# Two-layer hybrid attention block with experts: the output projection taken by tiles of its inner dimension, values projected as columns, the bias stored already shifted

## The chip, the cores and the metric

One core of one Trainium2 chip runs the whole program. The metric is the device time of one execution in microseconds. The kernel before took 1543.55 us, the median of three runs from 1542.72 to 1544.74.

## The reference

The input is 256 tokens of 1024 channels, ahead of which 16 meta tokens are set: 272 tokens in all, in fp32. Two layers follow one another. What matters of a layer is this:

```
h = rmsnorm(h_res, g_mix[l])
z = h @ w_in[l]                                # 1024 -> 1792
qa, ka, va, qb, kb, vb, uc = split(z)          # 512, 128, 128, 256, 256, 256, 256
qa, ka, qb, kb = head-wise rmsnorm with gains
o_a = sliding_window_attention(...)            # 8 q heads of 64, 2 kv heads, window 128, sinks, bias
o_b = diff_attention(...)                      # 4 heads: softmax of 2 halves, p0 - lam * p1, causal, bias,
                                               # then an rmsnorm of each head's output
o_c = multiscale_pool(uc)                      # trailing means of 2, 4, 8, 16 minus the token, a linear map
mix = concat(o_a, o_b, o_c)                    # 512 + 256 + 256 = 1024
h_res = h_res + mix @ w_out[l]                 # the output projection, 1024 x 1024
h = rmsnorm(h_res, g_ffn[l])
f = swiglu (layer 0)  or  top-2-of-8 expert swiglu (layer 1)
h_res = h_res + f
```

The bias of a score depends on the distance of query and key alone (32 buckets, 12 heads). The output drops the meta tokens.

## The kernel before

**Layout.** Activations are held transposed: X and H are 128 x 8 x 272, channels on the partitions in eight k-tiles, tokens along the free axis. The tokens are cut in three tiles, META (16), REAL0 (128) and REAL1 (128). Products with weights are exact to more than one pass: each weight is split in a high part that is rounded (written as fp32r) and a low part that is the rest, the activation likewise, and three products are summed, high x high, low x high, high x low. The weights come in chunks of 1 MB (2048 columns of 128 partitions), each of two units of 1024 columns. ScalarE (`round_unit`, L1249) or GpSimd (L1937) rounds a unit into `t_hi`, VectorE (`split_unit`, L1514) or GpSimd (L1877) subtracts that into `t_lo`. Each of the two has four slots, used in the order of the units. The raw chunks lie in a ring of seven slots (`TRUNK_RING`), which SyncE's queue fills in the order of `CHUNKS` (L692): seven chunks of `w_in`, four of `w_out`, then gate and up in turn, and down. A slot is filled again when the two units that lay in it are split (`unit_split`). The expert part after layer 1 uses the same ring lengthened to fourteen slots; it runs eight experts in a loop.

**Banks.** Eight PSUM banks; `plan_banks` gives each product job its bank in program order, six in rotation for most jobs, two for head outputs and mean squares. A job waits until the job six places before it is drained.

**Order of the work.** Each engine's instructions are written out in one order, which is also its queue. In a layer, `project` runs the names of `PROJECTIONS` in order. Query and key jobs are columns: 8 k-tiles x 3 products give 128 outputs x 272 tokens; ScalarE squares them, TensorE takes the mean over a head behind the next job (`head_square`, L856), VectorE takes a reciprocal and scales out of the bank (`normalise`, L1553 and L1556; four pieces of 32 partitions for kb). Values are rows: tokens on the partitions, 256 columns (L833 to L835), in three token tiles, two jobs a chunk; the chunk of ka and va is multiplied whole. ScalarE copies them to `v_all`.

**Bias.** TensorE makes a row of 399 values a head (L816), VectorE masks it (L1577), GpSimd's queue stores it to DRAM and loads it back as `bias_rev`, 128 partitions each one element further on (L1883, L1885), and twelve products with the matrix `flip` (L946) turn the partitions round; ScalarE and VectorE copy these to `bias`.

**Attention.** `unit_steps(l)` lists steps: in step n, TensorE makes the scores of unit n (a head of a query tile; group A, then group B, 36 units in layer 0, 24 in layer 1), turns the probabilities of unit n-3 and multiplies those of unit n-4 with the values. VectorE adds the bias and takes the minimum of the scores (L1634), closes the sums of a group A tile (L1640, L1671, L1672, L1678) and for group B mixes the two probabilities of unit n-2 (L1651, L1653, L1657). A tile's heads are turned (L923) seven steps after its last scores, rounded by ScalarE (L1374) and split by VectorE (L1697) into `mix_hi` and `mix_lo`. In the first four steps `keep_warm` adds two products that nobody reads (L961). GpSimd zeroes padding when ka0 is done, then, when uc1 is drained, does the pooling and rounds and splits the first four units of `w_out`.

**Output projection.** A chunk of `w_out` holds all rows and 256 columns. Ahead of the last turning of heads TensorE runs k-tiles 0, 1, 2, 3, 6, 7 of four output columns (`early_outputs`); behind it k-tiles 4 and 5 of these and all eight of the other four columns. ScalarE and VectorE round and split the last four units of `w_out` in between, and the first two gate units, at d = 1, 3 and 5. VectorE adds each column to X (L1707), ScalarE squares it, TensorE sums the mean square (L793).

## Time and profile before

| | us |
|---|---|
| median of three runs | 1543.55 |
| the profiled execution | 1542.9 |
| its span | 1541.3 |
| PE busy, share of the span | 1462.1, 95% |
| DVE busy | 1191.0, 77% |
| ACT busy | 1009.8, 66% |
| POOL busy | 76.8, 5% |
| layer 0, projections, from the first product to uc1's last | 23.8 to 83.3 |
| layer 0, attention and output projection | 83.3 to 186.3 |
| layer 1, projections | 398.8 to 455.8 |
| layer 1, attention and output projection | 455.8 to 537.5 |
| experts | from about 556 |

PE, DVE, ACT, POOL and SP are TensorE, VectorE, ScalarE, GpSimd and SyncE. Busy time of PE counts a product from its start to a modelled end, and products overlap, so a stretch that is busy all through is not one in which the engine is at its peak; the distance between two starts is what a product costs. PEclk is the granted TensorE clock as a share of 2.4 GHz; its other level is 1.2 GHz. "[0.64 <-DVE arena L1556]" behind an instruction says that its engine was idle for 0.64 us ahead of it and what ended that.

### The profile page before, as it was taken

Reading aid. Unit: us, or ns where it says so; the run is one execution under the profiler, and the core shown is the slowest. Engines: PE = TensorE matmul, PEld = TensorE weight load, DVE = VectorE, ACT = ScalarE, POOL = GpSimd, SP = SyncE. Lnnn points to the kernel's source line nnn. Section 1 sums busy time; section 2 is a strip of 40 time slices with the busy share of each in tenths; the row PEclk is TensorE's granted clock in tenths of the full one; section 3 lists DMA queues with packets and bytes.
Section 4 is the critical chain, followed back from the end, with each engine's and each line's share of the span. In section 5 each row is a group of like instructions: output and inputs, shape, how many; then the busy total and the mean of one; then the engine's idle time right before and its main releaser. Section 6 shows DMA issues by size and latency. Waiting matters only on the chain.

```text
span 1541.3 us, 23158 instructions
## 1 busy us (share of the span) xinstructions
PE 1462.1 (95%) x7932; PEld 1255.7 (81%) x7932; DVE 1191.0 (77%) x1491; ACT 1009.8 (66%) x1339; POOL 76.8 (5%) x96
## 2 busy tenths in 40 slices
PE   6998899999898889999999999999999999999994
PEld 5987799999886878878878878878878887887883
DVE  5757455544657389988989899988998899889994
ACT  4346344443445267778777878778778777787773
POOL 0150000000114010000000000000000000000001
PEclk9998999999999999999999999999999999999997
DMA  9420495555421299999999999999999999999942
GB/s 314 159 77 1 133 346 165 176 168 177 136 83 56 75 377 396 391 365 387 375 360 394 366 361 393 377 359 383 377 362 378 379 374 368 385 367 368 387 170 97
DMA packets 213257, 437.76 MB, mean 284 GB/s; under 512 B 6912, under 2 KB 63416, under 8 KB 213192
## 3 DMA queue, kind: packets, MB, share of 16 engines
q1 hardware_dynamic: 206544, 412.18, 74.6%
q0 software_dynamic: 6096, 23.19, 3.9%
q10 hardware_dynamic: 552, 1.53, 0.3%
q8 instruction: 40, 0.66, 0.2%
q14 instruction: 25, 0.20, 0.0%
HBM read 420.60 MB, written 16.27 MB: 283 GB/s over the span
## 4 chain that ended last, share of the span: by engine, by line
PE 87%; DVE 6%; issue 3%; ACT 2%; DMA 1%; POOL 0%; POOLq 0%; DVEq 0%; SPq 0%; ACTq 0%
PE bank L1158 13%; PE bank L1156 13%; PE bank L1157 13%; PE bank L1183 6%; PE bank L1185 6%; PE bank L1184 6%; PE bank L762 5%; PE bank L760 5%; PE bank L761 5%; PE bank L1168 1%; PE bank L907 1%; PE bank L983 1%; PE bank L986 1%; PE bank L985 1%; PE bank L870 1%
## 5 line engine op out<-in xcount | busy, mean ns | idle before, releaser
L1745 DVE TENSOR_TENSOR w_lo<-ring,w_hi 128x1024 fp32r<-128x1024 f32 x672 | 798.6, 1220 | 97.4 <-ACT w_hi L1421 82.9
L1421 ACT CAST w_hi<-ring 128x1024 fp32r<-128x1024 f32 x672 | 699.5, 1053 | 172.6 <-PE bank L1158 94.6
L1156 PE MATMUL bank<-w_hi,te_hi 128*128 128x512 f32 x896 | 353.4, 394 | 1.7 <-DVE arena L1792 1.7
L1158 PE MATMUL bank<-w_hi,te_lo 128*128 128x512 f32 x896 | 350.0, 391 | 0.0
L1157 PE MATMUL bank<-w_lo,te_hi 128*128 128x512 f32 x896 | 349.0, 389 | 0.0
L1514 DVE TENSOR_TENSOR t_lo<-ring,t_hi 128x1024 fp32r<-128x1024 f32 (+1 forms) x103 | 121.8, 1201 | 106.5 <-ACT t_hi L1249 106.5
L1156 PEld LDWEIGHTS bank<-w_hi,te_hi 128*128 128x128 f32 x896 | 168.3, 188 | 35.6 <-issue 1.8
L1158 PEld LDWEIGHTS bank<-w_hi,te_lo 128*128 128x128 f32 x896 | 168.2, 188 | 35.7
L1157 PEld LDWEIGHTS bank<-w_lo,te_hi 128*128 128x128 f32 x896 | 168.4, 188 | 34.2
L1183 PE MATMUL bank<-w_hi,hid_hi 128*128 128x512 f32 x448 | 179.2, 400 | 2.3 <-DVE hid_lo L1841 2.3
L1185 PE MATMUL bank<-w_hi,hid_lo 128*128 128x512 f32 x448 | 176.9, 395 | 0.0
L1184 PE MATMUL bank<-w_lo,hid_hi 128*128 128x512 f32 x448 | 176.7, 394 | 0.0
L1249 ACT CAST t_hi<-ring 128x1024 fp32r<-128x1024 f32 x104 | 105.1, 1031 | 69.0 <-PE bank L762 69.0
L762 PE MATMUL bank<-h_lo,t_hi 128*128 128x272 f32 (+1 forms) x504 | 145.5, 289 | 0.0
L1183 PEld LDWEIGHTS bank<-w_hi,hid_hi 128*128 128x128 f32 x448 | 84.4, 188 | 24.2 <-DVE w_lo L1745 5.0
L1185 PEld LDWEIGHTS bank<-w_hi,hid_lo 128*128 128x128 f32 x448 | 84.4, 188 | 19.8
L1184 PEld LDWEIGHTS bank<-w_lo,hid_hi 128*128 128x128 f32 x448 | 84.6, 189 | 18.7
L761 PE MATMUL bank<-h_hi_ffn,t_lo 128*128 128x272 f32 x344 | 99.2, 288 | 0.0
L760 PE MATMUL bank<-h_hi_ffn,t_hi 128*128 128x272 f32 x344 | 98.5, 286 | 0.0
L762 PEld LDWEIGHTS bank<-h_lo,t_hi 128*128 128x128 f32 x504 | 94.8, 188 | 0.0
L760 PEld LDWEIGHTS bank<-h_hi_ffn,t_hi 128*128 128x128 f32 x344 | 65.2, 189 | 0.0
L761 PEld LDWEIGHTS bank<-h_hi_ffn,t_lo 128*128 128x128 f32 x344 | 64.6, 188 | 0.0
(225 smaller groups left out, 1791.5 us busy)
## 6 DMA issues: line engine op xcount, KB each, us to landing
ring<-in_w_exp_gate SPq DMA_DIRECT2D x112, 1024.0 KB, 6.9
ring<-in_w_exp_up SPq DMA_DIRECT2D x112, 1024.0 KB, 7.3
ring<-in_w_exp_down SPq DMA_DIRECT2D x112, 1024.0 KB, 7.1
ring<-in_w_in SPq DMA_DIRECT2D x14, 1024.0 KB, 8.9
ring<-in_w_ffn_gate SPq DMA_DIRECT2D x11, 1024.0 KB, 5.4
ring<-in_w_ffn_up SPq DMA_DIRECT2D x11, 1024.0 KB, 5.3
x_scratch<-work POOLq DMA_DIRECT2D x2, 4352.0 KB, 21.7
ring<-in_w_out SPq DMA_DIRECT2D x8, 1024.0 KB, 5.9
```

Of the source, the lines that this page charges most:

```text
L760: pe.matmul(o[:, t0:T], w_h[:, m, cols], hi[:, k, t0:T], start=first and k == k0, stop=False)
L761: pe.matmul(o[:, t0:T], w_l[:, m, cols], hi[:, k, t0:T], start=False, stop=False)
L762: ins = pe.matmul(o[:, t0:T], w_h[:, m, cols], lo[:, k, t0:T], start=False, stop=last and k == k1 - 1)
L1156: pe.matmul(o[:, :], te_hi[:, k, :], hi[:, cols], start=k == 0, stop=False)
L1157: pe.matmul(o[:, :], te_hi[:, k, :], lo[:, cols], start=False, stop=False)
L1158: ins = pe.matmul(o[:, :], te_lo[:, k, :], hi[:, cols], start=False, stop=k == KT - 1)
L1183: pe.matmul(o[:, :], h_hi, hi[:, cols], start=s == 0 and q == 0, stop=False)
L1184: pe.matmul(o[:, :], h_hi, lo[:, cols], start=False, stop=False)
L1185: ins = pe.matmul(o[:, :], h_lo, hi[:, cols], start=False, stop=last)
L1421: nc.scalar.copy(w_hi[:, n % SLOTS, :], unit_weights(n)).then_inc(unit_rounded, 1)
L1514: V.tensor_tensor(t_lo[:, n % SLOTS, 0:w], trunk_weights(n), t_hi[:, n % SLOTS, 0:w].bitcast(F32), ALU.subtract).then_inc(unit_split, 1)
L1745: V.tensor_tensor(w_lo[:, n % SLOTS, :], unit_weights(n), w_hi[:, n % SLOTS, :].bitcast(F32), ALU.subtract).then_inc(unit_split, 1)
```

## The change

- va and vb are projected as columns (va0, vb0, vb1), like queries; ScalarE copies them to `v_cols`, TensorE turns the three token tiles with fp32 transposes behind the next job (`transpose_values`), ScalarE copies these to `v_all`. The job va1 is gone.
- The bias rows are stored 32 times over, and four loads of 32 partitions each read them back already turned; `flip`, its products and the copies are gone.
- `keep_warm` is gone.
- A chunk of `w_out` now holds two k-tiles and all columns; the chunks are fetched in the order of k-tiles 0 1, 2 3, 6 7, 4 5. GpSimd rounds and splits all eight units of a layer: the high parts lie in `t_hi` and `t_lo`, the low parts in place in the ring. Four are prepared ahead of the pooling, four behind it. A ring slot of these four chunks is filled again only when the last output column is complete.
- The products of k-tiles 0 to 3 (group A's) are jobs `part`, one output column in each of the eight steps that follow the last turning of group A's heads; VectorE adds each to X a step later. Behind the last turning stand the jobs `mix` with k-tiles 6, 7, 4, 5 for all eight columns.
- VectorE splits the first two gate units at the start of `norm`, and ScalarE rounds them behind the second square.

```diff
-PROJECTIONS = ["qa0", "qa1", "qa2", "qa3", "ka0", "va0", "va1", "qb0", "qb1", "kb0", "kb1", "vb0", "vb1", "uc0",
-               "uc1"]
+PROJECTIONS = ["qa0", "qa1", "qa2", "qa3", "ka0", "va0", "qb0", "qb1", "kb0", "kb1", "vb0", "vb1", "uc0", "uc1"]
-EARLY_OUT = 4
-EARLY_K, LATE_K = [0, 1, 2, 3, 6, 7], [4, 5]
+OUT_PAIRS = [0, 1, 3, 2]
+EARLY_K, LATE_K = [0, 1, 2, 3], [6, 7, 4, 5]
+def early_column(l, n):
+    last = max(m for m, _, _, _, _, _, tr in unit_steps(l) if tr and tr[0] == "A")
+    return n - last - 1 if 0 <= n - last - 1 < KT else None
...
+        def out_unit(l, i):
+            n = OUT_UNITS[l][i]
+            at = (n % 2) * UNIT
+            return (t_hi if i < SLOTS else t_lo)[:, n % SLOTS, :], low_in_place[:, (n // 2) % TRUNK_RING, at:at + UNIT]
...
             for n, chunk in enumerate(CHUNKS):
-                if n >= TRUNK_RING:
+                if n >= TRUNK_RING and CHUNKS[n - TRUNK_RING][0] == "out":
+                    full(sp, ("mix", CHUNKS[n - TRUNK_RING][1], KT - 1))
+                elif n >= TRUNK_RING:
                     sp.wait_ge(unit_split, 2 * (n - TRUNK_RING) + 2)
...
-                    elif n < TRUNK_RING:
+                    elif n < TRUNK_RING - OUT_CHUNKS:
                         sp.wait_ge(unit_split, N_TRUNK + 2 * (n - TRUNK_RING) + 2)
-                    elif n == TRUNK_RING:
+                    elif n == TRUNK_RING - OUT_CHUNKS:
                         full(sp, ("mix", DEPTH - 1, KT - 1))
...
+            def transpose_values(l, name):
+                key = ("vt", l, name)
+                o = open_job(key)
+                drained(pe, ("z", l, name))
+                for kt in (META, REAL0, REAL1):
+                    t0 = TOKENS[kt][0]
+                    ins = pe.transpose(o[:, kt * P:(kt + 1) * P], v_cols[:, VALUES.index(name), t0:t0 + P], ident)
+                close(ins, key)
...
-                    for h in range(N_BIAS):
-                        key = ("bias", h)
-                        o = open_job(key)
-                        close(pe.matmul(o[:, 0:T], const("flip"), bias_rev[:, h, :], start=True, stop=True), key)
...
+                def out_products(key, ks):
+                    o = open_job(key)
+                    d, t0 = key[2], first_token(l)
                     for k in ks:
+                        i = (EARLY_K + LATE_K).index(k)
+                        pe.wait_ge(unit_split, OUT_UNITS[l][i] + 1)
+                        w_h, w_l = out_unit(l, i)
+                        cols = slice(d * P, (d + 1) * P)
+                        pe.matmul(o[:, t0:T], w_h[:, cols], mix_hi[:, k, t0:T], start=k == ks[0], stop=False)
+                        pe.matmul(o[:, t0:T], w_l[:, cols], mix_hi[:, k, t0:T], start=False, stop=False)
+                        ins = pe.matmul(o[:, t0:T], w_h[:, cols], mix_lo[:, k, t0:T], start=False,
+                                        stop=k == ks[-1])
...
-                    if tr == groups(l)[-1]:
-                        early_outputs()
                     if tr:
                         transpose_heads(l, tr)
+                    d = early_column(l, n)
...
+                    if d is not None:
+                        out_products(("part", l, d), EARLY_K)
                 for group in groups(l):
                     drained(pe, ("ot", l, group))
...
                 for d in range(KT):
+                    out_products(("mix", l, d), LATE_K)
...
+            def rows_of_values(l, name):
+                o = full(act, ("vt", l, name))
+                at = P * VALUES.index(name)
+                act.wait_ge(zeros_set, l + 1)
+                nc.scalar.copy(v_all[0:N_META, META, at:at + P], o[0:N_META, 0:P])
+                drain(nc.scalar.copy(v_all[:, REAL0:REAL1 + 1, at:at + P],
+                                     o[:, P:3 * P].rearrange("p (t n) -> p t n", t=2)), ("vt", l, name))
...
+                if split and which:
+                    for i in range(2):
+                        dve.wait_ge(*trunk_unit_free(n + i))
+                        split_unit(n + i)
                 drained(dve, ("ms", l, which))
...
+                    if early_column(l, n - 1) is not None:
+                        residual(l, "part", early_column(l, n - 1))
                     if c and c[0] == "B":
...
-            pool.wait_ge(bias_loaded, 16)
+            full(pool, ("z", 0, "qa1"))
+            pool.dma_start(dist_dram, dist[0:N_BIAS, :].unsqueeze(1).to_broadcast([N_BIAS, QUARTER, N_DIST])).then_inc(
+                dist_stored, 16)
+            def out_units(l, which):
+                for i in which:
+                    n = OUT_UNITS[l][i]
+                    pool.wait_ge(ring_full[(n // 2) % TRUNK_RING], 16 * (n // 2 // TRUNK_RING + 1))
+                    hi, lo = out_unit(l, i)
+                    G.tensor_copy(hi, trunk_weights(n)).then_inc(unit_rounded, 1)
+                    pool.wait_ge(unit_rounded, n + 1)
+                    G.tensor_tensor(lo, trunk_weights(n), hi.bitcast(F32), ALU.subtract).then_inc(unit_split, 1)
...
                 G.memset(probs_t[:, :, META * P:META * P + P], 0.0).then_inc(zeros_set, 1)
+                if l == 0:
+                    pool.wait_ge(dist_stored, 16)
+                    for p0 in range(0, P, QUARTER):
+                        pool.dma_start(bias[p0:p0 + QUARTER, :, :],
+                                       bass.AP(tensor=dist_dram.tensor, offset=P - 1 - p0,
+                                               ap=[[N_DIST - 1, QUARTER], [QUARTER * N_DIST, N_BIAS],
+                                                   [1, T]])).then_inc(bias_loaded, 16)
                 drained(pool, ("z", l, "uc1"))
+                out_units(l, range(SLOTS))
...
+                out_units(l, range(SLOTS, 2 * SLOTS))
```

## Rows read from the trace of the kernel before

**Rows 1.** The page, part 1: busy time, share of the span, instructions.

```profile
PE 1462.1 (95%) x7932; PEld 1255.7 (81%) x7932; DVE 1191.0 (77%) x1491; ACT 1009.8 (66%) x1339; POOL 76.8 (5%) x96
```

**Rows 2.** Waits of SyncE's DMA queue, 560 to 1540 us: total, times, longest.

```profile
SPq L714 <- DVE w_lo L1745: 741.1, 320, 8.8
```

**Rows 3.** Windows: length, busy us of each engine, PEclk, DMA share, GB/s.

```profile
83.27:89.69 6.42, 6.42 (x31) 5.32 (x29) 2.21 (x5) 4.00 (x11) 5.24 (x12) 1.00 0.00 0
89.69:118.21 28.52, 25.62 (x171) 22.54 (x170) 19.16 (x85) 12.71 (x51) 16.43 (x13) 0.94 0.24 74
129.73:151.61 21.88, 16.06 (x92) 12.87 (x91) 15.17 (x58) 14.68 (x46) 0.00 (x0) 0.88 0.00 1
151.61:186.30 34.69, 31.30 (x212) 29.43 (x211) 13.04 (x22) 9.79 (x17) 1.37 (x2) 0.93 0.29 91
458.27:479.63 21.36, 18.49 (x126) 16.32 (x127) 14.60 (x55) 9.06 (x32) 20.11 (x18) 1.00 0.15 51
491.96:505.37 13.41, 8.56 (x49) 7.76 (x47) 8.30 (x29) 6.83 (x22) 0.00 (x0) 0.73 0.01 2
505.37:537.45 32.08, 28.55 (x214) 27.20 (x214) 10.54 (x20) 7.80 (x15) 0.00 (x0) 0.95 0.22 69
```

**Rows 4.** Windows of two projection jobs of layer 0, PE alone.

```profile
37.22:40.43 3.21, 3.21 (x27) 1.00 0.04 12
45.06:50.82 5.76, 5.76 (x51) 1.00 0.96 319
```

**Rows 5.** Timeline of DVE in the projections of layer 0.

```profile
68.33 1.85 DVE L1553 RECIPROCAL rstd<-rstd 128x272 f32<-128x272 f32 x1
70.22 2.03 DVE L1556 SCALAR_TENSOR_TENSOR kb_pad<-bank,gains,rstd 32x272 f32<-32x272 f32 x4
72.29 2.36 DVE L1514 TENSOR_TENSOR t_lo<-ring,t_hi 128x1024 fp32r<-128x1024 f32 x2
```

**Rows 6.** DMA issues, 0 to 120 us: KB, median us to landing.

```profile
work<-dist_scratch POOLq DMA_DIRECT2D x1, 1632.0 KB, 9.7
...
dist_scratch<-arena POOLq DMA_DIRECT2D x1, 18.7 KB, 4.6
```

**Rows 7.** Timeline of PE: start, duration, instruction, count.

```profile
89.83 1.16 PE L961 MATMUL bank<-k_pad,cst 128*128 128x272 f32 x4
...
90.97 1.16 PE L961 MATMUL bank<-k_pad,cst 128*128 128x272 f32 x4
```

**Rows 8.** Timeline of POOL in layer 0.

```profile
83.92 0.16 POOL L1915 MEMSET H<- 128x16 f32 x2 [30.22 <-ACT arena L1309]
...
93.02 1.04 POOL L1937 CAST t_hi<-ring 128x1024 fp32r<-128x1024 f32 x1
...
96.43 1.03 POOL L1937 CAST t_hi<-ring 128x1024 fp32r<-128x1024 f32 x1
...
100.96 2.36 POOL L1877 TENSOR_TENSOR t_lo<-ring,t_hi 128x1024 fp32r<-128x1024 f32 x1
```

**Rows 9.** Timelines of DVE and, last row, of PE, beside GpSimd's work.

```profile
21.52 2.90 DVE L1531 SCALAR_TENSOR_TENSOR H<-X,par,rstd 128x272 f32<-128x272 f32 x4
...
25.48 1.73 DVE L1531 SCALAR_TENSOR_TENSOR H<-X,par,rstd 128x272 f32<-128x272 f32 x4
...
101.29 2.05 DVE L1671 TENSOR_TENSOR arena<-arena 128x8 f32<-128x8 f32 x1
...
114.31 0.16 DVE L1671 TENSOR_TENSOR arena<-arena 128x8 f32<-128x8 f32 x1
...
105.03 0.66 PE L907 MATMUL bank<-arena,work 128*128 128x64 f32 x4 [2.15 <-DVE work L610]
```

**Rows 10.** Timelines of DVE (first row) and PE, end of layer 0's attention.

```profile
154.34 0.42 DVE L1689 TENSOR_TENSOR H<-H,g_out 128x256 f32<-128x256 f32 x1
...
161.53 0.38 PE L923 MATMUL bank<-cst,H 128*128 128x128 f32 x2
163.21 0.36 PE L983 MATMUL bank<-mix_hi,t_hi 128*128 128x272 f32 x1 [1.29 <-DVE mix_lo L1697]
```

200 lines of the change are left out of this document (69 added, 131 removed).

## The prediction, made before the changed kernel ran

> **What bounds the kernel now.** I read the page first. TensorE is busy 95% of the span [rows 1], so only what shortens its work or its idle time counts. Then the waits of the DMA queue in the expert part: SyncE's queue spends 741 us waiting there for VectorE to give ring slots back [rows 2], so the weights wait for the compute and not the compute for the weights. The change leaves the experts as they are, apart from when their first chunks are fetched; their 980 us should move as a block. What is left is the two attention blocks. The windows cut them into stretches [rows 3]: the bias products (6.4 us), group A of layer 0 (28.5), the end of its group B from where group A is complete (21.9), and from the last head values to the end of the mean square (34.7); the same in layer 1 (21.4 for group A, 13.4, 32.1). In each PE busy is well under the stretch in group B (16.1 of 21.9, 8.6 of 13.4) and the granted clock there is 0.88 and 0.73: idle time at the reduced level. That is the room the change aims at.
>
> **Values turned.** One column job, 24 products of 272 columns, takes 3.2 us; the row form's first value job, 48 products, 5.8 us [rows 4]. Before, each value chunk is 72 row products, about 8.6 us; both chunks 17.2 a layer. After, three column jobs, 9.6, and nine fp32 transposes. No row has these transposes alone in line; the nearest is a product of 128x128 in the attention, below 0.15 us each, so 0.4 us a name and 1.2 in all (between 0.5 and 2.5). On TensorE alone 6.4 us a layer go away. But VectorE comes late next. A key tile of group B takes it 1.85 + 2.03 us, a split of a chunk 2.36 [rows 5], a query tile 1.85 + 0.5. The value chunks were its breathing space. From the end of qb1 it must do two query tiles (4.7), two splits (4.6) and two key tiles (7.8), 17.1 us plus about 1 us until the first can start; uc0 takes the bank of kb1, which the last of these drains, six bank uses later (it was uc1 before, one value product later). TensorE has only 14.3 us there (four jobs of 3.2 with three or four small ones). So I expect a stall of 3 to 3.8 us ahead of uc0, and a net gain of 3.9 minus about 1.0 for a dip of the clock behind the stall: **2.9 a layer, 5.8 in all**. Bounds: nothing (every saving waits for VectorE) and 6.9 a layer.
>
> **Bias.** The duplicates of the keys and the 12 flip products end in the 6.4 us of the stretch [rows 3]; 1.0 is the duplicates and the k_pad copies behind them would hold the attention for another 1.4, as in layer 1. What goes is 4.0 us. In their place stand one store and four loads on GpSimd's queue. The loads move the 1632 KB of the old one, which landed 9.7 us after issue [rows 6]; the store grows from 19 to 613 KB, at the same rate 3.6 us more. Issued at about 37 and 50, all is there at about 65, against a need at 81: hidden with 16 us to spare. **-4.0**; ends: -5 and, with a late bias, +3.
>
> **Warm products.** A step with its two products takes 1.14 us in the first four steps of layer 0, from one L961 group to the next [rows 7]. Without them VectorE's part sets about 0.6; but TensorE is then half idle, and at the reduced clock a step is again about 1 us. **-1.2** in layer 0 and 0 in layer 1; ends -2.2 and +2 each.
>
> **All units prepared on GpSimd.** A unit costs it 1.04 + 2.36 us, with the gaps 3.42 (first row to the next unit's) [rows 8]. Before, it pooled for 9.1 us from the drain of uc1 and prepared four units, in all 22.9 us. Now eight, 36.6 us, four ahead of the pooling. None of this is late for TensorE: units 0 to 3 are ready 13.7 us after the drain, long before group A ends; pooling at 22.8, against a need some 36 us after it in layer 1; units 4 to 7 at 36.6. ACT and VectorE lose four units a layer, all in the last stretch, where they made TensorE wait.
>
> What it costs is told by VectorE's rows. L1671, 128x8 elements, takes 0.16 us alone and 2.05 us when it meets GpSimd's subtraction of 100.96; it ends with that. The four products L1531 of 21.52 take 2.90 instead of 1.73, across GpSimd's first subtraction [rows 9]. Both read two SBUF tensors. L1634 and the copies, which read a bank, keep their time. L1653 and L1657, the mixing of group B, are of L1531's operation with two SBUF tensors; none meets GpSimd's work here, and I price them like L1531, between nothing and a full meeting each. Every such meeting costs the rest of GpSimd's instruction: on average (2.36 squared + 1.04 squared) / (2 x 3.42) = 0.97 us, and 2.2 us for two in a row, since the second meets the next instruction (a cast, mostly: 1.2).
>
> The page "SBUF — State Buffer" of the Trainium skill (Who interferes with whom) makes this a rule: a VectorE instruction with two SBUF inputs and a GpSimd instruction that reads SBUF shut each other out for a whole instruction. No row of this trace shows L1653 and L1657 in that place. By the rule group B pays the 8.5 us below; going by observed meetings alone it pays nothing and the time would be 1524.
>
> Group A, layer 0: six meetings (L1640 and L1671 of three tiles), one short one in the pooling, 5.2 us, against 2.2 of two now: +3.0. Layer 1: 3.2 against 2.6: +0.6. Group B: it starts in layer 0 about 33 us after the drain of uc1 (34.8 now, less 4.0 and 1.2, plus 3.0), so one unit meets it: +2 (0 to 5). In layer 1 group A is only 21.4 us long [rows 3]; group B's first mixing comes 27 us after the drain and GpSimd works until 38. A unit there takes 1.5 to 1.8 us for either engine; with two locked instructions it takes 3.7, so three units, 3 x 2.2 = **+6.5** (0 to 11, the whole overlap). Sum of the locks: **+12.1**.
>
> **Products beside group B.** Eight jobs of 12 products, 1.55 us each: 12.4 us in layer 0, 11.4 in layer 1 with 256 columns. The stretch of layer 0 from 129.73 has 16.1 us busy; at a clock of 0.88, some 2.3 of it come from the reduced level, 13.8 is work. 13.8 + 12.4 + 0.8 of remaining idle time = 27.0 instead of 21.9: +5.1. Layer 1: 8.6 - 2.7 + 11.4 = 17.3 instead of 13.4: +3.9. VectorE gets eight adds of 0.44 us; it has 15.2 of 21.9 us now [rows 3]. Bounds: +1 (all hidden) and +12.4, +11.4 (nothing hidden).
>
> **The last stretch.** Now the heads are ready at 154.8, but TensorE turns them at 161.53, behind 72 early products, and waits for mix_lo until 163.21 [rows 10]. After: 3.1 us for VectorE's chain, 1.7 from the turning to mix_lo, 96 products 12.4, six mean squares between them 2.8, 2.1 from the last product to the end of the mean square, 1.5 for a reduced clock behind the idle 3.1 us: 23.5 instead of 34.7, -11.2, less 0.1 to 0.6 for the two gate splits that VectorE now does while the last square is summed: -11. Layer 1: 22.4 instead of 32.1: -9.7. Those two splits are hidden by ACT's square, the product and the root (1.8 us of 2.4). Ends: -14 and -7 each.
>
> SyncE's queue fetches four chunks of the next part only when the last output column is full. In layer 0 three gate and up chunks are already there, some 18 us of products; in layer 1 three expert chunks, and the experts start about 19 us later. Cost nothing; the queue's long waits for slots [rows 2] say that it catches up.
>
> **Sum.** Layer 0: -2.9 - 4.0 - 1.2 + 3.0 + 2.0 + 5.1 - 11.0 = -9.0. Layer 1: -2.9 + 0 + 0.6 + 6.5 + 3.9 - 9.7 = -1.6. Together -10.6. The profiled execution took 1542.9 (span 1541.3), 0.65 below the median of 1543.55; 1542.9 - 10.6 = 1532.3, some 1533 by the median. I say 1532.
>
> **Rivals.** (1) The locks are absorbed, because two of group B's instructions are not locked or because the steps have slack: 12.1 us less, 1520. For it: no row shows them. Against it: the lock of 101.29, 1.9 us over its 0.16, was followed by 2.15 us of idle TensorE [rows 9]; nothing was absorbed. Chance 0.17. (2) Slower: the products beside group B hide nothing. TensorE runs its instructions in order, and if the chain score, exp, mixing, turning stays as long as it is and each step waits for it behind its 1.55 us of products, the full 23.8 us come on top instead of 9.0: +14.8, 1547. It decides from about 19.6 us on. For it: waits there are for VectorE's mixing in each step; against it: TensorE's products of step n cover exactly the time in which VectorE works on step n+1, since scores run two steps ahead. Chance 0.08. (3) VectorE does not hold up uc0: TensorE keeps the 6.4 us a layer, 7 us less, 1525. Chance 0.15. (4) The bias does not come in time, so the change gives back its 4 us and more: 1540 or above. Against it the 16 us. Chance 0.04. (5) Idle time of the locks pulls the clock down in both group A stretches, +7: 1540. Chance 0.12.
>
> **Numbers.** The forecast has 0.44. The range 1518 to 1543 takes in rivals 1, 3, 4, 5 and leaves out most of rival 2. A change under 0.2% (3.1 us) cannot be told from none here. Faster by more: the forecast but for its upper edge, rivals 1 and 3 and half of 5: 0.83. Within: 0.09. Slower: 0.08.
>
> **What would show it.** A gap of TensorE ahead of uc0, with VectorE's kb_pad rows ahead of it; no stretch between key duplicates and first scores but about 1.4 us; L1640's and L1671's successors at 1 to 2 us, and the mixing of group B in layer 1 stretched during GpSimd's work and not after; PE busy near the whole stretch in the last eight steps of group B; 3 us of idle TensorE ahead of the last turning, and no wait for a split in the output products. I am wrong if group B in layer 1 is no longer than its products make it, or if TensorE waits in every step there after GpSimd is done.

## The result, and the profile after

The changed kernel takes 1515.84 us (median of 4 runs, 1515.01 to 1520.83) against 1544.14 (1542.72 to 1545.08) of the kernel before on the same chip: a ratio of 0.9827, 95% interval 0.9813 to 0.9842. It is 28.3 us faster; the forecast was 10.6, and the time lies 2 us below the range of 1518 to 1543. The profiled execution took 1515.77 us, with a span of 1514.1.

The page of the changed kernel, part 1, answers to [rows 1]:

```profile
PE 1432.5 (95%) x7750; PEld 1230.9 (81%) x7750; DVE 1191.7 (79%) x1493; ACT 1001.6 (66%) x1331; POOL 104.7 (7%) x115
```

TensorE lost 29.6 us of busy time, a little more than the span did (27.2), although its product instructions became only 182 fewer. GpSimd gained 27.9 us. VectorE and ScalarE have nearly what they had.

Now the windows of the changed kernel, in the columns of [rows 3]. Those that start at 80.28, 82.71, 148.94, 443.10, 476.75 and 489.92 answer to rows of [rows 3]. The rest are: from the first scores of group B to the last scores and to the last head values in layer 0 (both at 108.47) and to the last scores in layer 1 (458.80), the whole way from the end of layer 0's attention to the duplicates of the keys in layer 1 (172.06), and from the end of layer 1's attention to the experts (511.79).

```profile
80.28:82.71 2.43, 1.08 (x7) 0.60 (x5) 0.00 (x0) 1.90 (x5) 1.70 (x2) 1.00 0.00 0
82.71:108.47 25.76, 23.32 (x154) 21.29 (x155) 18.07 (x84) 12.26 (x50) 24.54 (x27) 0.87 0.00 1
108.47:136.68 28.21, 24.20 (x158) 22.19 (x158) 22.96 (x95) 16.53 (x66) 8.74 (x5) 0.88 0.00 1
108.47:148.94 40.47, 36.06 (x252) 33.52 (x251) 30.80 (x120) 21.51 (x81) 8.74 (x5) 0.92 0.00 1
148.94:172.06 23.12, 18.41 (x114) 16.75 (x114) 7.47 (x17) 6.01 (x13) 1.43 (x2) 0.85 0.03 3
172.06:440.65 268.59, 256.40 (x1965) 253.00 (x1965) 152.42 (x191) 119.76 (x182) 5.64 (x9) 0.97 0.62 206
443.10:458.80 15.70, 14.76 (x111) 13.33 (x111) 11.76 (x55) 8.63 (x32) 15.09 (x16) 1.00 0.00 1
458.80:476.75 17.95, 11.88 (x81) 9.80 (x81) 17.04 (x52) 8.27 (x36) 17.18 (x16) 1.00 0.01 1
476.75:489.92 13.17, 12.05 (x97) 11.10 (x96) 9.46 (x30) 6.91 (x22) 1.05 (x1) 1.00 0.01 2
489.92:511.79 21.87, 21.23 (x164) 20.21 (x164) 7.50 (x19) 4.11 (x11) 0.00 (x0) 1.00 0.02 2
511.79:529.26 17.47, 12.61 (x94) 9.67 (x91) 14.44 (x36) 10.29 (x16) 0.00 (x0) 1.00 1.04 391
```

The same cuts in the kernel before, where [rows 3] do not have them: last values to mean square in either layer, group B up to the last values in either layer, its first part in layer 1, the way between the layers, and the way to the experts.

```profile
151.85:186.29 34.44, 31.06 (x211) 29.19 (x210) 13.04 (x21) 9.79 (x17) 1.36 (x2) 0.93 0.29 91
505.61:537.43 31.82, 28.29 (x212) 26.94 (x213) 10.54 (x19) 7.80 (x15) 0.00 (x0) 0.96 0.22 69
118.21:151.85 33.64, 27.13 (x157) 23.34 (x157) 24.22 (x112) 21.45 (x81) 0.00 (x0) 0.82 0.00 1
479.63:505.61 25.98, 20.23 (x127) 17.88 (x127) 18.63 (x77) 15.12 (x57) 0.00 (x0) 0.86 0.13 42
479.63:491.96 12.33, 11.43 (x80) 9.88 (x79) 10.33 (x49) 8.30 (x35) 0.00 (x0) 1.00 0.27 86
186.29:455.81 269.52, 260.79 (x2026) 256.46 (x2027) 151.62 (x190) 118.83 (x179) 5.69 (x9) 0.99 0.56 186
537.43:556.60 19.17, 14.09 (x93) 11.14 (x91) 14.69 (x37) 10.52 (x16) 0.00 (x0) 0.91 1.03 391
```

Set beside the forecast, stage by stage (us, after minus before; the starts of the windows give the first and the last row):

| stretch | predicted | measured |
|---|---|---|
| up to the duplicates of the keys, layer 0 | -2.9 | 80.28 - 83.27 = -3.0 |
| duplicates to first scores | -4.0 | 2.43 - 6.42 = -4.0 |
| group A, layer 0 (warm -1.2, locks +3.0) | +1.8 | 25.76 - 28.52 = -2.8 |
| group B, layer 0 (lock +2, parts +5.1) | +7.1 | 40.47 - 33.64 = +6.8 |
| last stretch, layer 0 | -11.0 | 23.12 - 34.44 = -11.3 |
| between the attentions (layer 0's swiglu, projections of layer 1) | -2.9 | 268.59 - 269.52 = -0.9 |
| group A, layer 1 (locks +0.6) | +0.6 | 15.70 - 21.36 = -5.7 |
| group B up to the last values, layer 1 (locks +6.5, parts +3.9) | +10.4 | 17.95 + 13.17 - 25.98 = +5.1 |
| last stretch, layer 1 | -9.7 | 21.87 - 31.82 = -9.9 |
| from there to the end | 0 | 1002.3 - 1003.9 = -1.6 |

The right column adds to -27.3; the spans differ by -27.2, and the rest is rounding. (The duplicates of the keys in layer 1, 2.46 us before and 2.45 after, stand in no row.) Five rows of ten hold nearly the whole miss of 16.6 us: the two of group A (10.9), group B of layer 1 (5.3), and the tail (1.6), less 2.0 between the attentions.

The timeline of TensorE in the changed kernel: start, duration, instruction, count, and in brackets the idle time before it with what ended it.

```profile
73.83 0.39 PE L781 MATMUL bank<-h_hi_mix,t_hi 128*128 128x272 f32 x1 [2.62 <-DVE kb_pad L1550]
...
82.71 1.03 PE L887 MATMUL bank<-k_pad,arena 128*128 128x16 f32 x8 [1.35 <-ACT k_pad L1319]
84.08 0.30 PE L906 MATMUL bank<-cst,work 128*128 128x128 f32 x1 [0.34 <-ACT work L1342]
...
151.99 0.66 PE L940 MATMUL bank<-cst,H 128*128 128x128 f32 x2 [3.05 <-DVE H L1687]
154.16 0.56 PE L974 MATMUL bank<-mix_hi,t_lo 128*128 128x272 f32 x1 [1.51 <-DVE mix_lo L1695]
...
468.80 0.41 PE L906 MATMUL bank<-cst,work 128*128 128x128 f32 x2 [1.54 <-DVE work L1655]
...
494.71 0.41 PE L940 MATMUL bank<-cst,H 128*128 128x128 f32 x2 [0.47 <-DVE H L1687]
```

The reader sees here the stall ahead of uc0 (2.62); the first four steps of group A, whose eight score products now stand in one row of 1.03 us, where before each of the four steps carried 1.16 us of warm products as well [rows 7]; the two waits behind the last values of layer 0 (3.05 and 1.51); a mixing in layer 1 for which TensorE waits; and the chain over the heads in layer 1, of which 0.47 us of waiting is left.

### The profile page after: what moved, and what is told of

It is laid out like the page before. It is cut to its first block, busy times and chain, and to the rows that moved or that the text cites. A ratio compares the mean times of both kernels' runs of the same rounds, so it can differ in the third digit from the quotient of the medians.

```text
span 1514.1 us, 22806 instructions
## 1 busy us (share of the span) xinstructions
PE 1432.5 (95%) x7750; PEld 1230.9 (81%) x7750; DVE 1191.7 (79%) x1493; ACT 1001.6 (66%) x1331; POOL 104.7 (7%) x115
## 4 chain that ended last, share of the span: by engine, by line
PE 64%; DVE 3%; issue 3%; ACT 1%; DMA 0%; POOL 0%; POOLq 0%; DVEq 0%; ACTq 0%
PE bank L1149 14%; PE bank L1147 13%; PE bank L1148 13%; PE bank L1174 6%; PE bank L1176 6%; PE bank L1175 6%; PE bank L1159 1%; ACT w_hi L1409 1%; DVE te_lo L1777 0%; PE bank L1115 0%; PE bank L924 0%; PE bank L974 0%; DMA ring<-y_scratch,row_u 0%; PE bank L976 0%; PE bank L975 0%
## 5 line engine op out<-in xcount | busy, mean ns | idle before, releaser
L1502 DVE TENSOR_TENSOR t_lo<-ring,t_hi 128x1024 fp32r<-128x1024 f32 (+1 forms) x95 | 112.4, 1200 | 98.3 <-ACT t_hi L1240 98.3
L783 PE MATMUL bank<-h_lo,t_hi 128*128 128x272 f32 (+1 forms) x552 | 160.3, 290 | 0.0
L1240 ACT CAST t_hi<-ring 128x1024 fp32r<-128x1024 f32 x96 | 97.1, 1030 | 69.2 <-PE bank L783 69.2
L783 PEld LDWEIGHTS bank<-h_lo,t_hi 128*128 128x128 f32 x552 | 104.7, 190 | 0.0
L781 PE MATMUL bank<-h_hi_mix,t_hi 128*128 128x272 f32 (+1 forms) x208 | 63.7, 306 | 8.5 <-DVE kb_pad L1550 5.9
L1961 POOL DMA_DIRECT2D y_scratch<-arena x8 | 4.3, 536 | 938.1 <-ACT arena L1398 938.1
## 6 DMA issues: line engine op xcount, KB each, us to landing
ring<-in_w_ffn_up SPq DMA_DIRECT2D x11, 1024.0 KB, 10.9
```

What stands on the lines that cost most here:

```text
L781: pe.matmul(o[:, t0:T], w_h[:, m, cols], hi[:, k, t0:T], start=first and k == k0, stop=False)
L783: ins = pe.matmul(o[:, t0:T], w_h[:, m, cols], lo[:, k, t0:T], start=False, stop=last and k == k1 - 1)
L1502: V.tensor_tensor(t_lo[:, n % SLOTS, 0:w], trunk_weights(n), t_hi[:, n % SLOTS, 0:w].bitcast(F32), ALU.subtract).then_inc(unit_split, 1)
```

## The experiments

All are timed in three or more rounds beside the kernel before on the same chip. "After" is the changed kernel, 1515.84 us. It was timed in another set of rounds than the experiments; the kernel before took 1543.86 to 1544.14 us in all sets. The 95% interval of a ratio is some 2 us to either side, or more, so a difference from after of 2 us or less is read from the windows and not from the medians.

**1. The warm products put back.** Into the changed kernel, in the first four steps of group A (`keep_warm` is as it was in the kernel before):

```diff
+                    if n < 4:
+                        keep_warm(l)
```

> The changed kernel with keep_warm put back, as in the kernel before: two fp32 products of 272 columns in each of the first four steps of a layer's attention. Theory W (the warm products are in TensorE's queue between the first scores, so they add their full length): group A of layer 0 goes from 25.8 to about 28.5 us, that of layer 1 from 15.7 to about 18.7, +5 to +6 us in all, about 1521.5. Rival C (they keep the clock up and cost only about 0.5 us a step, as I forecast): +1.2 us or less, about 1517, with the reduced clock around 86 to 92 us gone.

Measured: 1525.40 us (1524.59 to 1526.71), ratio to before 0.9882 (0.9866 to 0.9898); 9.6 us above after, where 5 to 6 were expected. Its windows of group A in either layer, and of layer 0 from the first scores of group B to the last:

```profile
83.43:112.32 28.89, 25.01 (x170) 21.78 (x171) 20.34 (x85) 12.69 (x50) 27.59 (x28) 0.97 0.00 1
112.32:142.04 29.72, 25.99 (x158) 24.29 (x158) 20.96 (x94) 16.93 (x66) 5.67 (x3) 0.80 0.01 2
449.12:468.73 19.61, 18.49 (x126) 16.32 (x127) 12.84 (x55) 9.06 (x32) 18.62 (x22) 1.00 0.00 1
```

Group A is 3.1 us longer in layer 0 and 3.9 in layer 1. In layer 1 the clock is 1.00 with and without them and PE busy grows by 3.7 us (14.76 to 18.49): TensorE was the bound, and the products cost what they take. In layer 0 they cost less than that, since the clock is 0.97 with them and 0.87 without. A further 2.6 us of the span lie behind group A of layer 0, where group B runs at 0.80 instead of 0.88 up to its last scores (+1.5) and the stretch behind its last values is 1.1 us longer. They also shift VectorE against GpSimd. The groups of VectorE in group A of layer 1, of this kernel:

```profile
L1677 DVE TENSOR_TENSOR arena<-arena 128x8 f32<-128x8 f32 x1 | 0.7, 682 | 0.0
L1644 DVE TENSOR_TENSOR arena<-arena,neg_sink 128x8 f32<-128x8 f32 x1 | 0.5, 549 | 0.0
```

and of the changed kernel without them:

```profile
L1669 DVE TENSOR_TENSOR arena<-arena 128x8 f32<-128x8 f32 x1 | 0.2, 156 | 0.0
L1636 DVE TENSOR_TENSOR arena<-arena,neg_sink 128x8 f32<-128x8 f32 x1 | 0.2, 166 | 0.0
```

VectorE's two sums are 0.9 us longer here. How much of that reaches TensorE the rows do not say for certain: of the 3.9 us, 3.7 are its busy time and only 0.2 its idle time, so 3.0 to 3.7 us belong to the products. In layer 0 the same two operations, twice each, took 3.9 us in all against 2.3; if all of that is on the path, 1.6 of its 3.1 us is locks, and 1.5 the products less what they give back through the clock.

**2. The warm products taken out of the kernel before**, nothing else:

```diff
-                    if n < WARM_STEPS:
-                        keep_warm(l)
```

> The kernel before with nothing changed but keep_warm left out (its products write nothing that is read). Theory W: -3 us a layer, about 1538. Rival C: -1.2 us in all or slower, 1543 or above. Where group A's first scores come back to back and the stretch up to group B shrinks by under 1.5 us in layer 0, W falls.

Measured: 1544.16 us (1540.32 to 1545.49), ratio 0.9997 (0.9987 to 1.0007): nothing in the median, so the expected 6 us did not come. The ten runs have two levels, though: three took 1540.3 to 1541.8 us at a mean clock of 0.978, seven 1544.0 to 1545.5 at 0.972 or 0.973. The profile is of one of the seven (1544.30). Its windows of group A of either layer:

```profile
90.91:117.95 27.04, 24.49 (x155) 22.30 (x154) 19.08 (x85) 12.37 (x51) 16.40 (x13) 0.81 0.25 78
459.83:479.26 19.43, 16.49 (x110) 14.63 (x111) 14.88 (x57) 8.73 (x32) 18.52 (x18) 0.92 0.17 55
```

Group A is shorter by 1.5 and 1.9 us here too, but the clock in it falls from 0.94 to 0.81 and from 1.00 to 0.92 [rows 3], and the six stretches behind, up to the mean squares, take 3.3 us back: 1.4 in the two of layer 0's group B, 0.3 to 0.7 in each of the others. Another 1.2 us was lost ahead of group A, where the edit changes nothing. So one edit is worth nothing in the median of one kernel, about 3 us in three runs of ten, and 9.6 us in the other kernel. A difference that the rows of layer 1 show is what stands beside it. VectorE's two sums there, in the kernel before:

```profile
L1640 DVE TENSOR_TENSOR arena<-arena,neg_sink 128x8 f32<-128x8 f32 x1 | 1.8, 1811 | 0.0
L1671 DVE TENSOR_TENSOR arena<-arena 128x8 f32<-128x8 f32 x1 | 1.2, 1168 | 0.0
```

and in this one:

```profile
L1669 DVE TENSOR_TENSOR arena<-arena 128x8 f32<-128x8 f32 x1 | 2.0, 1999 | 0.0
L1638 DVE TENSOR_TENSOR arena<-arena,neg_sink 128x8 f32<-128x8 f32 x1 | 0.6, 586 | 0.0
```

TensorE idles 2.5 us in group A behind VectorE's copies, which stand behind these; in the changed kernel the sums take 0.16 each, TensorE is busy 14.76 of 15.70 us, and its clock stays at 1.00. That this idle time decides whether the clock falls is argued from these rows; no run took the locks alone out of the kernel before.

**3. The late units off GpSimd, by leaving them out.** Units 4 to 7 of a layer are rounded and split over 8 of their 1024 columns only:

```diff
-                    G.tensor_copy(hi, trunk_weights(n)).then_inc(unit_rounded, 1)
+                    cols = slice(0, UNIT if i < SLOTS else 8)
+                    G.tensor_copy(hi[:, cols], trunk_weights(n)[:, cols]).then_inc(unit_rounded, 1)
```

(the split likewise; the low part is left out, and its products read the high part in its place).

> The changed kernel, but of the last four units of w_out in each layer GpSimd rounds and splits only 8 of 1024 columns (the rest of the low part is left out and its products read the high part), so that GpSimd has finished before group B. Theory L (group B in layer 1 is 17.9 us long up to its last scores, where it was 12.3, because VectorE's L1651 and L1655 are shut out by GpSimd's whole instructions): that stretch goes back to 12.3 to 12.8 us and layer 0's first steps of group B from 13.4 to 11.5, -6 to -7.5 us in all, about 1509. Rival P (that stretch is long because the banks or GpSimd's pooling come late): no change, 1515.5.

Measured: 1508.89 us (1507.25 to 1509.72), ratio 0.9777 (0.9761 to 0.9794), 7.0 below after, as expected. Group B of layer 0, up to its last scores, falls from 28.21 us at a clock of 0.88 to 24.98 at 1.00, that of layer 1 from 17.95 to 12.87 us. VectorE's groups in layer 1 show why; first the changed kernel (mean ns of one behind the busy time), then this one.

```profile
L1655 DVE SCALAR_TENSOR_TENSOR work<-work,arena 128x144 f32<-128x144 f32 x4 | 4.4, 1090 | 0.1
L1651 DVE SCALAR_TENSOR_TENSOR arena<-arena,lam_s 128x1 f32<-128x1 f32 x4 | 3.9, 984 | 0.1
```

```profile
L1656 DVE SCALAR_TENSOR_TENSOR work<-work,arena 128x144 f32<-128x144 f32 x4 | 1.5, 369 | 0.1
L1652 DVE SCALAR_TENSOR_TENSOR arena<-arena,lam_s 128x1 f32<-128x1 f32 x4 | 1.3, 324 | 0.1
```

In layer 1 eight instructions cost 5.5 us more beside GpSimd, and group B is 5.1 us longer. In the changed kernel GpSimd's casts of these units start at 464.04, 467.45, 470.87 and 474.31, and the mixings follow them at 464.14, 467.56, 470.97 and 474.43: four steps of group B last as long as one unit each, 3.4 us, and TensorE waits for the mixing 0.8 to 1.6 us in each (the row of 468.80 above is one).

**4. All eight units left out in the same way** (the pooling then also starts earlier).

> The changed kernel with all eight units of each layer rounded and split over 8 of their 1024 columns only (the output is not the reference's; TensorE's products stay as they are), to be set beside the late units alone, which gave 1508.9 us. Theory G (group A hardly meets GpSimd: its locked rows L1636 and L1669 are 0.41, 0.05, 0.97, 0.87, 0.32 in layer 0 and 0.32 and 0 in layer 1, some 2 us above the unlocked 0.16 each, and part of that is in TensorE's shadow): 1 to 3 us below that run, 1506 to 1508. Rival (the prediction's term for group A, +3.6 us above the kernel before, stands and only the warm products' removal hid it): 4 us or more below it, 1505 or less, all of it in the two stretches of group A.

Measured: 1507.93 us (1507.16 to 1509.13), ratio 0.9771 (0.9755 to 0.9787), 1.0 below experiment 3, which is less than the runs of either spread. Its group A takes 22.93 us in layer 0 against 25.42 of experiment 3, and 15.68 against 15.72 in layer 1; 1.5 us of the gain in layer 0 come back in the next stretch at a lower clock (0.87 instead of 1.00). So the units' meetings in group A of the changed kernel cost about 2.5 us in layer 0 and nothing in layer 1. The rival (4 us or more, all in group A) falls; the theory's 1 to 3 us is met at its edge.

**5. GpSimd's units in quarters.** Does a lock last as long as GpSimd's instruction, or as long as its work?

```diff
-                    G.tensor_copy(hi, trunk_weights(n)).then_inc(unit_rounded, 1)
+                    for c in range(0, UNIT, 256):
+                        ins = G.tensor_copy(hi[:, c:c + 256], trunk_weights(n)[:, c:c + 256])
+                    ins.then_inc(unit_rounded, 1)
```

(the split likewise).

> The changed kernel (1515.8 us) with each of GpSimd's rounds and splits of a unit cut into four of 256 columns. Theory S (an operation of VectorE with two operands in SBUF waits until GpSimd's running instruction ends, so the wait is at most that instruction's length, 2.35 us whole and about 0.6 a quarter): the rows L1651 and L1655 of group B of layer 1 fall from 1.39 to 1.45 and 1.09 us to 0.6 to 0.8, the lockstep of 3.41 us breaks, group B falls from 17.95 us to 14 to 15, and the total is 1511 to 1513. Rival (GpSimd keeps VectorE out over the whole of its run of instructions, or VectorE's cost is one of shared speed and not of waiting): group B keeps 17.5 to 18.5 us and the total is 1515 to 1518, more by GpSimd's added starts.

Measured: 1513.52 us (1512.35 to 1515.01), ratio 0.9802 (0.9786 to 0.9818), 2.3 below after, which the medians alone would not show; the expected 1511 to 1513 is missed by 0.5. VectorE's groups in group B of layer 1, and the window of that stretch and the next:

```profile
L1655 DVE SCALAR_TENSOR_TENSOR work<-work,arena 128x144 f32<-128x144 f32 x4 | 2.9, 721 | 0.1
L1651 DVE SCALAR_TENSOR_TENSOR arena<-arena,lam_s 128x1 f32<-128x1 f32 x4 | 1.8, 461 | 0.1
```

```profile
458.16:472.41 14.25, 11.68 (x80) 9.87 (x80) 13.34 (x52) 8.23 (x36) 13.42 (x24) 1.00 0.01 2
472.41:487.47 15.06, 11.95 (x97) 11.13 (x96) 11.75 (x30) 6.80 (x22) 12.54 (x21) 1.00 0.01 2
```

The eight instructions now take 4.7 us instead of 8.3, and the lockstep is gone: 14.25 us instead of 17.95. That is 14 to 15 us, as expected, and not the rival's 17.5 to 18.5: the wait goes with the length of the single instruction. The next stretch gives 1.9 back, since GpSimd is still at work in it (12.54 us busy there, 1.05 in the changed kernel). A unit in quarters takes it longer: four quarters of a split take 2.78 us even in group A, where a whole one takes 2.35, and one unit follows the next after 4.23 us instead of 3.41. Beside VectorE's mixings it is held up in turn: the four splits there take 2.79, 2.99, 3.19 and 2.98 us, and the casts 1.50 to 1.81 instead of 1.43.

**6. The late units on ScalarE and VectorE** in the first four steps behind group A, GpSimd's pass over them taken out:

```diff
+                    if late_unit(l, n) is not None:
...
+                        nc.scalar.copy(out_unit(l, i)[0], trunk_weights(m)).then_inc(unit_rounded, 1)
...
-                out_units(l, range(SLOTS, 2 * SLOTS))
```

(VectorE's split stands in the step after the next.)

> The changed kernel (1515.8 us) with the four late units of each layer prepared in the first four steps after group A, rounded by ScalarE and split by VectorE, and none of it by GpSimd. Theory L (GpSimd's work beside group B's first steps shuts VectorE's products of two operands in SBUF out): group B of layer 1 falls from 17.95 us to about 13.5, the locked L1651 and L1655 take 0.5 us each again, and the four rounds of 0.5 and splits of 0.7 us give some of that back on idle ScalarE and VectorE: 6 to 7 us faster in all, about 1509. Rival (these two engines carry group B's steps, so each added instruction costs its full duration, about 1.2 us by eight units is 9.6 us): no gain, 1516 to 1520.

Measured: 1516.44 us (1516.19 to 1517.69), ratio 0.9825 (0.9808 to 0.9841): no gain; the rival had it right. Layer 1, from group B's first scores on:

```profile
459.92:472.80 12.88, 11.44 (x81) 9.88 (x80) 11.04 (x49) 8.28 (x35) 4.87 (x8) 1.00 0.01 2
472.80:489.68 16.88, 13.71 (x97) 12.75 (x96) 12.31 (x36) 10.51 (x26) 0.00 (x0) 0.90 0.00 1
489.68:512.65 22.97, 21.19 (x165) 20.17 (x164) 9.55 (x21) 4.12 (x11) 0.00 (x0) 1.00 0.02 4
```

The 5.1 us of the locks go, and the next stretches are 3.7 and 1.1 us longer, with ScalarE 3.6 and VectorE 2.9 us busier in the first of them. What the locks cost, the added work on these two engines costs again: both carry every step of group B.

**7. All parts behind the attention**, ahead of the last turning, instead of one beside each step of group B:

```diff
+                    if tr == groups(l)[-1]:
...
+                        for d in range(KT):
+                            out_products(("part", l, d), EARLY_K)
...
-                    if d is not None:
-                        out_products(("part", l, d), EARLY_K)
```

(VectorE's adds move with them.)

> The changed kernel with all eight part jobs of a layer put together ahead of the last turning of heads, as the kernel before did with its early columns, not one beside each step of group B. Theory B (a step of group B leaves TensorE idle and at the reduced clock, and the products fill that): layer 0's 50.2 us from the 31st step to the end of the mean square become about 53, layer 1's 35.1 about 41; +8 to +10 us, about 1525. Rival S (the place of the products does not matter, only that the splits are prepared early and the warm and flip products are gone): +2 us or less, 1517.

Measured: 1530.27 us (1528.75 to 1531.90), ratio 0.9918 (0.9901 to 0.9934), 14.4 above after. Of layer 0 the windows from group B's first scores on, and the last stretch of layer 1:

```profile
108.56:132.11 23.55, 18.80 (x110) 15.77 (x110) 19.69 (x84) 15.02 (x59) 8.76 (x5) 0.86 0.01 1
132.11:144.89 12.78, 9.00 (x47) 8.20 (x48) 7.84 (x29) 6.42 (x22) 0.00 (x0) 0.70 0.01 2
144.89:176.33 31.44, 29.79 (x211) 28.26 (x210) 10.87 (x25) 6.01 (x13) 1.42 (x2) 0.96 0.02 3
493.99:523.06 29.07, 27.65 (x213) 26.62 (x213) 9.38 (x23) 4.12 (x11) 0.00 (x0) 0.97 0.03 4
```

In layer 0 group B up to the last scores is 4.7 us shorter, the last steps 0.5 longer, the end 8.3 longer. In layer 1 the four parts ahead of the last values cost nothing where they stood: without them group B and its last steps take 17.99 and 13.14 us, with them 17.95 and 13.17, and the end grows by 7.2. The place of the products is worth 4.2 us in layer 0, 7.2 in layer 1 and, in the profile, 1.8 in the tail; that is more than the 8 to 10 expected.

**8. Layer 0's parts four steps later**, so that four stand ahead of the last values, three between these and the last turning, and one behind it, as layer 1 has them:

```diff
-    return n - last - 1 if 0 <= n - last - 1 < KT else None
+    d = n - last - 1 - SHIFT[l]          # SHIFT = [4, 0]
+    return d if 0 <= d < KT else None
```

> The changed kernel (1515.8 us) with layer 0's eight parts of the output projection issued four steps later, so that the last three of them fall behind the last values as in layer 1. Theory C (in layer 1 it is those parts that cover the chain over the heads, the waits ahead of L940 and for mix_lo, and hold the clock at 1.00): the 3.05 us and the 1.51 us of idle TensorE behind layer 0's last values go, the stretch from the last values to the mean square falls from 23.1 us by 4 or more beside the parts moved into it, and the total falls by 4 to 4.6 us, to about 1511.5. Rival (the parts cost the same wherever they stand, the waits are in the shadow of something else): 1515 to 1517, the idle moves to group B's end.

Measured: 1515.99 us (1513.51 to 1518.28), ratio 0.9814 (0.9795 to 0.9833): within 0.2% of after, in two levels: two runs at 1513.5 and 1513.8 us, two at 1518.1 and 1518.3. The profile is of one of the upper two. The windows from group B's first scores on:

```profile
111.89:137.28 25.39, 20.37 (x111) 17.70 (x110) 18.42 (x84) 15.45 (x59) 6.32 (x4) 0.80 0.00 1
137.28:150.74 13.46, 12.16 (x95) 11.46 (x96) 9.41 (x33) 6.50 (x22) 0.00 (x0) 1.00 0.01 2
150.74:173.92 23.18, 22.72 (x162) 21.01 (x161) 8.96 (x21) 6.00 (x13) 1.43 (x2) 1.00 0.02 3
```

The mechanism is there: in the end stretch TensorE is busy 22.72 of 23.18 us at a clock of 1.00, where it idled 4.7 us at 0.85. But the sum of the three is 62.0 us against 63.6, not 4 us less: the first of them, with four parts (47 products) fewer in it, runs at 0.80 where the changed kernel's (28.21 us) ran at 0.88. Ahead of it, where the edit changes nothing, this execution was already behind, and reached group B 3.4 us later: from uc0's first product to the first scores it took 10.43 us instead of 8.88, as the clock dipped behind the stall, and group A took 28.17 us instead of 25.76, at 0.82 instead of 0.87.

**9. Chunk 6 of the projections' weights on GpSimd**, out of VectorE's queue (2 units a layer):

```diff
-                    if name in CHUNK_ENDS[:-2]:
+                    if name in CHUNK_ENDS[:-3]:
```

(in both queues; GpSimd rounds and splits these two units ahead of its own).

> The changed kernel (median 1515.8 us) with chunk 6 of the projections' weights (its two units) rounded and split by GpSimd instead of ScalarE and VectorE, in both layers. Theory P (TensorE waits 2.6 us ahead of the last key projection in each layer only because VectorE, behind its chunk 6 split, ends the normalise of the keys late): the two waits of about 2.6 us go, VectorE's chunk 6 work leaves its queue, and the time falls by 4 to 4.6 us, to about 1511.5. Rival (the last chunk is behind something else, the load of the ring or GpSimd's own slower pass of about 2.8 us a unit): the wait stays or gets longer and the time is 1516 or above. A smaller drop of 1 to 2 us would say that the clock at the start of group A takes part of it back.

Measured: 1516.66 us (1514.57 to 1522.00), ratio 0.9835 (0.9813 to 0.9857): no gain. The trace says why: the longest wait of TensorE ahead of uc0 and uc1 falls from 2.6 to 0.8 us, the duplicates start 1.7 us earlier in layer 0, and the way between the layers takes 265.15 us instead of 268.59. But layer 0's group A and B (up to the last scores) ran at 0.82 and 0.83 in this execution instead of 0.87 and 0.88, and took 2.4 and 1.9 us more. Not all of that is the clock. The second tile's sum in group A, in the changed kernel and in this one:

```profile
104.26 0.48 DVE L1669 TENSOR_TENSOR arena<-arena 128x8 f32<-128x8 f32 x1
```

```profile
103.14 2.31 DVE L1669 TENSOR_TENSOR arena<-arena 128x8 f32<-128x8 f32 x1
```

Here it meets GpSimd's subtraction of 103.08 almost from its start. The cast ahead of that subtraction begins 20.9 to 21.0 us after group A's first scores in both, but the sum 22.1 us after them here and 21.6 in the changed kernel: half a microsecond, lost by then at the lower clock, became a lock of 1.8. TensorE's waits for VectorE's copies in group A grow from 2.0 to 3.2 us, about half of the 2.4. Group A of experiment 8's profile has the same 2.31 and 3.2 us.

**10. Experiments 8 and 9 together.**

> Chunk 6 on GpSimd and layer 0's parts four steps later, the late units left with GpSimd. Alone, the first took 3.4 us out of layer 1's projections and ends and gave back in layer 0 at a granted clock of 0.82 to 0.83 in both groups; the second's runs lay at 1513.5 or at 1518.2. Theory A (the gains are real and add, the give-back is a lower clock that comes in some runs): median 1510 to 1513, with two levels about 4.5 us apart. Rival (what is gained ahead of group A is always given back by a lower clock in it, as the warm products' removal was in the kernel before): 1514.5 to 1517.

Measured: 1514.05 us (four runs: 1510.42, 1512.01, 1516.10, 1517.43), ratio 0.9815 (0.9797 to 0.9834). The two lower ones had a mean clock of 0.983 and 0.981, the two upper of 0.975 and 0.976. The profiled one (1510.42) keeps layer 1's gain of experiment 9 (265.05 us between the layers). Two levels, as the theory wanted, but the median lies above its 1510 to 1513 and short of the rival's 1514.5 to 1517; neither is settled.

**11. Experiments 6, 8 and 9 together.**

> The changed kernel (1515.8 us) with all three edits: chunk 6 on GpSimd, layer 0's parts four steps later, the late units on ScalarE and VectorE. If the three theories hold and the gains add: 1515.8 - 4.3 - 4.3 - 6.5 = about 1501. If the gains overlap (layer 0's parts now find TensorE idle less, GpSimd's chunk 6 delays its early units into group A's locks): 1503 to 1507. If any of the three stands for another bound, it comes no lower than its best single one, about 1509.

Measured: 1512.21 us (1510.39 to 1512.61), ratio 0.9791 (0.9775 to 0.9807). The expected 1501, or 1503 to 1507 if the gains overlap, did not come; in layer 0 the stretch from the last scores to the last values, 12.26 us in the changed kernel, took 17.72 at a clock of 0.75.

**12. Experiments 5, 8 and 9 together.**

> Chunk 6 on GpSimd, layer 0's parts four steps later, and GpSimd's units in quarters. If theories S and A both hold: 1506 to 1510, below the 1512.2 of the version with the late units on ScalarE and VectorE. If the quarters only cost GpSimd more starts: 1513 to 1517.

Measured: 1507.41 us (1507.21 to 1511.16), ratio 0.9764 (0.9748 to 0.9781): 8.4 below the changed kernel, 36.7 below the kernel before, and the fastest that computes the whole reference. Its windows of layer 1 are 15.77, 14.23, 16.59 and 21.89 us, and 264.98 lie between the layers. It lies in the expected 1506 to 1510. Set beside experiment 11 (1512.21, 1510.39 to 1512.61), making the locks shorter gained more than moving their work to a queue that is on the path.

## Why the prediction was off

The forecast fell short by 16.6 us of the profile's 27.2, and three steps of its sum carry nearly all of it: the price of the warm products (-1.2 in all, about -5 to -6 came), the locks of group A (+3.6 in all, about -3.2 came by VectorE's rows), and the parts in group B of layer 1 (+3.9, where -0.5 came). All three erred the same way. Point by point, by its own steps:

**Held.** Values turned, layer 0: -3.0 for -2.9, with the stall ahead of uc0 at 2.62 us (3 to 3.8 forecast, two shorter ones of 0.7 and 0.2 before it) and VectorE's kb_pad named as its cause. The figure itself is in part luck: 6.4 us less a stall of 3 to 3.8 is 2.6 to 3.4 and not the 3.9 that the prediction writes, and the 1.0 that it takes off for a dip of the clock did not come in this execution (1.00 from 70 to 82 us), though it did in experiment 8's. The two slips cancel. The bias: -4.0 for -4.0; its four loads landed in 8.2 us each, and 1.35 us of wait for the k_pad copies is what is left, as foreseen. Group B of layer 0: +6.8 for +7.1, with PE busy 25.06 of 27.11 us in the stretch that took 21.88 before. Its two terms are less exact than their sum: without the late units the first part is 3.2 us shorter (experiment 3), for locks of +2, and without the parts the whole is 4.1 us shorter (experiment 7), for +5.1. Last stretch of layer 0: -11.3 for -11.0; idle 3.05 and 1.51 us for 3.1 and 1.7. The lock on group B's mixing, for which no row of before stood: four steps in lockstep with GpSimd, where three units were forecast, and +5.6 us (5.1 by experiment 3) for +6.5. The rule of the Trainium skill, "SBUF — State Buffer", Who interferes with whom, by which a VectorE instruction with two SBUF inputs and a GpSimd instruction that reads SBUF shut each other out for a whole instruction, is borne out here by 1090 against 369 ns, and by the quarters of experiment 5, which bring it to 721.

**Missed: the warm products.** -1.2 and 0 were forecast; with the locks taken out by VectorE's rows, about -2.3 and -3.0 came. By TensorE's rows layer 1's share is larger, since 3.7 of the 5.7 us that its group A lost are busy time. Two things were wrong. I let VectorE's 0.6 us a step set the pace of the first four steps, but those hold scores alone, with free banks ahead, and TensorE runs all eight products in a row: 1.4 us from 82.71 to 84.08, where four steps of 1.14 us [rows 7] were 4.6. And for layer 1 the 0 stands without a row; I took it that the clock would take the gain back. In the kernel before it falls indeed (experiment 2: 0.92, with 1.5 of the 1.9 us gained in group A lost again in the three stretches behind), but in the changed one TensorE's clock held 1.00 without them (experiment 1). I priced the edit in the kernel before and carried the price over.

**Missed: the locks in group A.** +3.0 and +0.6 were forecast. By VectorE's rows the two sums of a tile cost about 1.7 us over their unlocked time in layer 0 and nothing in layer 1, where they had cost 2.2 and 2.7 before: -0.5 and -2.7. Experiment 4, in which the units are left out, puts the locks of the changed kernel at 2.5 and 0 us, for the 5.2 and 3.2 that the prediction gave them. My term used the mean wait of a random meeting. With two tiles' sums in this stretch in layer 0 and one tile's in layer 1 it is no mean, it is where each falls: in layer 1 one of the two sums began at 449.07, when 0.08 us was left of a cast of GpSimd's (448.12 to 449.15), and the other at 454.90, as its last early unit ended. The -2.7 of layer 1 hangs on that phase. It is no accident of one execution, as group A of layer 1 took 15.68 to 15.77 us in the profiles of experiments 3 to 7, 9, 11 and 12 as well, but it is easily lost: experiment 1, which moves the same instructions by a few us, puts 0.9 us of locks back there and 1.6 in layer 0, and the second tile's sum of layer 0, where the phase differs more from profile to profile, took 0.48 us here and 2.31 in two other profiles (experiments 8 and 9).

**Missed: group B of layer 1.** +6.5 for the locks was near (+5.6), +3.9 for the parts was wrong: the last steps became 0.5 us shorter (13.17 for 13.65). I had put all eight parts ahead of the last values, and then a chain of 3.1 us of idle TensorE behind them. In layer 1 only four stand ahead of the last values, three between these and the last turning, and one behind it. The three run while VectorE works on the heads, of whose chain 0.47 us of waiting is left, and the clock stays at 1.00. The forecast for the last stretch, -9.7, was met (-9.9) by other terms than its own: four parts more in it, and next to no idle time. Experiment 7 gives the parts' worth there as 7.2 us. The step that failed is the count of steps between the end of group A and the last values, which holds for layer 0 and was taken over.

**Missed, small.** The way between the attentions gave 0.9 us instead of 2.9. Layer 1's projections alone gave 1.5 (55.55 us for 57.05), the longest stall being 2.6 us as in layer 0 and the clock 0.94 where it was 0.97; layer 0's swiglu ahead of them took 0.6 more (213.04 us for 212.47, at 0.98 for 0.99). The tail gained 1.6, nearly all of it ahead of the experts: that stretch took 17.47 us at a clock of 1.00 where it took 19.17 at 0.91. That the fuller end of layer 1 keeps the clock up for it fits experiment 7 (0.97 in the end, 1.8 us longer tail), but no run varied it alone.

**The rivals.** "The locks are absorbed" came nearest in its time (1520), and not in its mechanism: in group B they cost about what was forecast, and in group A they were not absorbed: in layer 1 they did not happen, in layer 0 about half of them did. "A lower clock in both group A stretches" came in layer 0 (0.87 for 0.94, in a group A that was shorter all the same) and not in layer 1. The other three did not occur.

**Still open.** Which executions drop to the lower clock for longer; experiments 8 and 9 show only that a longer drop can put a lock behind it. The changed kernel had one run of four at 1520.83 and three within 0.9 us of 1515.0; experiments 8 and 10 had two and two, experiment 2 three and seven. Gains of 2 to 4 us ahead of group A in layer 0 show only in some runs for that reason.

## What to carry to other kernels

Price a removed filler (warm products, padding work) in the kernel that will be there, not in the one that is: here the same edit was worth nothing in the median before and 9.6 us after. What differed beside it, by the rows, was the engine's idle time. Where a second engine is to take over preparation, look at which instructions of the first read two operands in SBUF beside it, and cut the second engine's instructions short before moving the work to a queue on the path. Count steps anew in each layer that has another length: in layer 1 three jobs of products behind the last values covered the chain that stood open for 3.05 us in layer 0, where all eight stood ahead of them.
